# Gated recurrence: one product for both directions of a level, keys merged by token bit

**Profile.** One profiled execution on the slowest core, in us unless ns is written; L12 is line 12 of the kernel. 1 busy time (PEld: TensorE's weight loads), 2 busy tenths in 40 slices (PEclk: granted clock), 3 DMA queues, 4 the chain that ended last, 5 costly groups with the idle time before them and its releaser, 6 DMA issues.

```text
span 2154.5 us, 22485 instructions
## 1 busy us (share of the span) xinstructions
PE 2040.5 (95%) x9478; PEld 1068.7 (50%) x9478; DVE 728.5 (34%) x1230; ACT 303.8 (14%) x662; POOL 153.3 (7%) x200
## 2 busy tenths in 40 slices
PE   5999999999999999999989999998989999999998
PEld 4654468856453333333333333333378898643333
DVE  2476858244121111111111111111169543342213
ACT  2111130121121111100110011110034121020000
POOL 3023420010000000000000000000020100010100
PEclk8999999999999999999999999999999999999999
DMA  9888610231858999999999999999942211749995
GB/s 372 322 343 309 267 49 23 68 119 58 305 219 352 429 428 428 427 427 428 428 427 427 427 428 427 428 428 427 394 131 93 103 40 72 308 191 421 420 421 226
DMA packets 92507, 648.58 MB, mean 301 GB/s; under 512 B 9384, under 2 KB 14880, under 8 KB 48336
## 3 DMA queue, kind: packets, MB, share of 16 engines
q1 hardware_dynamic: 87952, 640.37, 72.5%
q0 software_dynamic: 4448, 6.67, 1.1%
HBM read 645.92 MB, written 1.10 MB: 300 GB/s over the span
## 4 chain that ended last, share of the span: by engine, by line
PE 79%; DMA 15%; DVE 2%; ACT 2%; issue 1%; SPq 0%; POOL 0%; DVEq 0%; POOLq 0%; ACTq 0%
PE ps L219 32%; PE ps L1770 14%; PE ps L1799 8%; DMA sb<-in_w_gate_up 7%; DMA sb<-in_w_down 6%; PE ps L2710 5%; PE ps L1486 5%; PE ps L2734 3%; PE ps L1753 2%; PE ps L639 2%; PE ps L224 2%; PE ps L2229 1%; DMA sb<-in_w_mod 1%; PE ps L656 1%; PE ps L764 1%
## 5 line engine op out<-in xcount | busy, mean ns | idle before, releaser
L219 PE MATMUL ps<-sb 128*128 128x128 f32 (+7 forms) x3514 | 743.1, 373 | 17.6 <-ACT sb L1859 7.7
L219 PEld LDWEIGHTS ps<-sb 128*128 128x128 f32 (+1 forms) x3514 | 524.6, 189 | 228.9 <-issue 185.4
L1770 PE MATMUL ps<-sb 128*64 128x512 f32 x2048 | 450.3, 596 | 3.7 <-DMA sb<-in_w_gate_up 3.3
L1770 PEld LDWEIGHTS ps<-sb 128*64 128x64 f32 x2048 | 144.1, 137 | 307.0 <-issue 292.5
L1799 PE MATMUL ps<-sb 128*64 128x512 f32 x1024 | 233.2, 611 | 44.9 <-DMA sb<-in_w_down 21.9
L1893 DVE TENSOR_SCALAR sb<-ps 128x512 f32<-128x512 f32 x32 | 33.6, 1048 | 476.7 <-PE ps L1770 476.7
L1799 PEld LDWEIGHTS ps<-sb 128*64 128x64 f32 x1024 | 87.3, 140 | 179.9 <-issue 179.9
L1497 DVE TENSOR_TENSOR sb<-ps,sb 128x512 f32<-128x512 f32 x64 | 44.2, 691 | 377.7 <-PE ps L1799 289.4
L1859 ACT COPY sb<-ps 128x512 f32<-128x512 f32 x32 | 18.7, 585 | 791.4 <-PE ps L224 791.4
L1486 PE MATMUL ps<-sb 128*128 128x512 f32 x256 | 115.4, 593 | 2.0 <-DVE sb L1497 2.0
L2710 PE MATMUL ps<-sb 128*64 128x512 f32 x512 | 112.8, 593 | 2.2 <-issue 2.2
(11 more groups left out here) (375 smaller groups left out, 1232.8 us busy)
## 6 DMA issues: line engine op xcount, KB each, us to landing
sb<-in_w_gate_up SPq DMA_DIRECT2D x128, 2048.0 KB, 24.0
sb<-in_w_down SPq DMA_DIRECT2D x62, 2048.0 KB, 26.2
sb<-in_w_in SPq DMA_DIRECT2D x24, 2048.0 KB, 8.2
sb<-in_w1e SPq DMA_DIRECT2D x32, 1024.0 KB, 17.3
sb<-in_w3e SPq DMA_DIRECT2D x32, 1024.0 KB, 19.0
sb<-in_w2e SPq DMA_DIRECT2D x32, 1024.0 KB, 21.8
sb<-in_w_ada SPq DMA_DIRECT2D x24, 1024.0 KB, 7.8
sb<-in_w_mod SPq DMA_DIRECT2D x16, 1024.0 KB, 10.7
```

Source lines behind the costliest of these rows:

```text
L219: last = te.matmul(o, l, r, start=i == 0, stop=i == len(pairs) - 1)
L1770: last = te.matmul(ps[64 * h:64 * h + 64, 512 * c:512 * c + 512], xg[k][:, t, 64 * m:64 * m + 64], w[:, at:at + 512], start=False, stop=t ...
```

**Timings so far.**

- time, median of 3 runs: 2162.28 us (2159.06 to 2163.48)
- span of the profiled execution: 2154.5 us
- PE busy: 2040.5 us (95%)
- DVE busy: 728.5 us (34%)
- ACT busy: 303.8 us (14%)
- L639 first and last start: 306.8 us, 379.8 us

**Task.**

```python
def hgrn2_chunk_scan(q, k, v, log_f, s0):
    ...
    def step(state, inp):
        qc, kc, vc, gc = inp
        cum = jnp.cumsum(gc, axis=2)
        o_inter = jnp.einsum('bhtk,bhkv->bhtv', qc * jnp.exp(cum), state)
        rel = cum[:, :, :, None, :] - cum[:, :, None, :, :]
        decay = jnp.where(lower_tri, jnp.exp(jnp.minimum(rel, 0.0)), 0.0)
        att = jnp.einsum('bhtk,bhtsk,bhsk->bhts', qc, decay, kc)
        o_intra = jnp.einsum('bhts,bhsv->bhtv', att, vc)
        ...
def hgrn2_gates(z, lb):
    ...
    f = lb + (1.0 - lb) * jax.nn.sigmoid(z.astype(jnp.float32))
    return (1.0 - f).reshape(b, n, HG_HEADS, HG_DK), jnp.log(f).reshape(b, n, HG_HEADS, HG_DK)
...
    o_lf, _ = hgrn2_chunk_scan(q_l, kf_l, v_l, gf_l, s_cf)
    o_lb, _ = hgrn2_chunk_scan(flip(q_l), flip(kb_l), flip(v_l), flip(gb_l), s_cb)
    y_hg_lat = hgrn2_readout(o_lf + flip(o_lb), lat[6], hg_norm_g)
...
```

**Patch.**

- `KM` holds, for each token, the key of the direction in which it acts at this level: the forward one where bit l is 0, the backward one where it is 1. ScalarE writes it for levels 0 to 6, as one instruction for a group and level. `KM` lies in the buffer of `ks`, which the diagonal products `dg` read.
- One product for each head and token half then serves both directions: `KM` as weights against 128 queries, read alternately in runs of B from the two direction arrays of `QF` (whose order is swapped).
- VectorE updates keys, queries and totals of both directions in one instruction each, the keys first, and the masked copies come after the updates.
- The copies of levels 5 and 6 move to ScalarE, as copies of row and column blocks, four for a token half at level 5 and two at level 6.
- The first keys 1-f (`KG`) are formed by VectorE and no longer by ScalarE; one set of ScalarE copies (`scalar_late(5)`) and the gate tanh move in its order.

```diff
...
         qin, ckv = P1.take(2, 768), P1.take(4, 256)
         krT, kr2 = P1.take(512), P1.take(512)
         qh = P1.take(8, 256)
+        FL0 = P1.at
         fl, fc = P1.take(2, 8, 256), P1.take(2, 8, 256)
         vh = P1.take(4, 1024)
         st = P1.take(2, 8, 128)
...
         kgt = P1.take(4, 512)
         gss = [P1.take(8, 256) for _ in range(2)]
         P2 = Arena(sb, SC0 + 4096 + 2 * 768 + 1024 + 1024 + 2048 + 4096, MODTOP)
+        QF0 = P2.at
         QF = P2.take(2, 8, 256)
         P2.take(4096)
         P2.take(2, 8, 128)
+        KG0 = P2.at
         KG = P2.take(2, 8, 256)
+        TT0 = P2.at
         tt_ = P2.take(2, 8, 128)
         AT = P2.take(2, 8, 128)
         ks = sb[:, SC0 + 4096:SC0 + 6144].rearrange("p (h t) -> p h t", t=256)
+        KM = ks
         oh = qh.rearrange("p h t -> p (h t)").rearrange("p (i h v) -> p i h v", i=2, v=128)
         AC_ = fl[:, :, 4:8, :].rearrange("p d h t -> p d (h t)").rearrange("p d (h t) -> p d h t", t=128)
         P3 = Arena(sb, SC0 + 4096 + 1536 + 1024 + 1024 + 2048, MODTOP)
...
         mix1 += [("xt", 0, 0, 1), ("wo", 1, 1), ("xt", 0, 1, 0), ("lg", 0, 0), ("xt", 0, 1, 1), ("lg", 0, 1)]
         bank.lay([2, 3, 4, 5, 6, 7], mix1)
         bank.lay([0, 1], [("g", c, i) for c in range(2) for i in range(2)])
+
+        def by_bit(base, B, at, n):
+            step = 2048 + B
+            v = sb[:, base + at:base + at + 2 * step].rearrange("p (e m) -> p e m", m=step)
+            return v[:, :, 0:2 * B * n].rearrange("p e (n two b) -> p e n two b", two=2, b=B)[:, :, :, 0, :]
 
         def two(v):
             return v.rearrange("p (t n) -> p t n", t=2)
...
                     last.then_inc(is_full(("dg", g, i)), 1)
             gate_blocks = [(c, i) for c in range(2) for i in range(2)]
             gw = []
-            te.wait_ge(s["KG"], 2)
             for l in range(8):
                 B = 1 << l
                 for g in range(2):
+                    if l < 7:
+                        te.wait_ge(s["KM"], 2 * l + g + 1)
                     if l:
                         te.wait_ge(s["hg_up"], 2 * (l - 1) + g + 1)
                     for i in range(2):
                         if l < 7:
                             o = opened(("lv", l, g, i))
-                            ov = o.rearrange("p (h n e b) -> p h n e b", h=4, e=2, b=B)
                             for hh in range(4):
                                 h = 4 * g + hh
-                                for d in range(2):
-                                    q = QF[:, d, h, 128 * i:128 * i + 128].rearrange("p (n e b) -> p n e b", e=2, b=B)
-                                    last = te.matmul(ov[:, hh, :, 1 - d, :], KG[:, d, h, 128 * i:128 * i + 128],
-                                                     q[:, :, 1 - d, :], start=True, stop=True)
+                                q = by_bit(QF0, B, 256 * h + 128 * i, 64 // B).rearrange("p e n b -> p n e b")
+                                last = mm(o[:, 128 * hh:128 * hh + 128], [(KM[:, h, 128 * i:128 * i + 128], q)])
                             last.then_inc(is_full(("lv", l, g, i)), 1)
                         else:
                             d = i
...
                             for hh in range(4):
                                 h = 4 * g + hh
                                 last = mm(o[:, 128 * hh:128 * hh + 128],
-                                          [(KG[:, d, h, 128 * d:128 * d + 128], QF[:, d, h, 128 - 128 * d:256 - 128 * d])])
+                                          [(KG[:, d, h, 128 * d:128 * d + 128], QF[:, 1 - d, h, 128 - 128 * d:256 - 128 * d])])
                             last.then_inc(is_full(("ac", g, d)), 1)
                     c, i = gate_blocks[(2 * l + g) // 4]
                     if l % 2 == 0 and g == 0:
...
                         tk = slice(128 * i, 128 * i + 128)
                         last = mm(o[:, 128 * hh:128 * hh + 128],
                                   [(AT[:, i, h, :], vh[:, i, hv]), (AC_[:, 1 - i, h, :], vh[:, 1 - i, hv]),
-                                   (QF[:, 0, h, tk], st[:, 0, h, :]), (QF[:, 1, h, tk], st[:, 1, h, :])])
+                                   (QF[:, 1, h, tk], st[:, 0, h, :]), (QF[:, 0, h, tk], st[:, 1, h, :])])
                     last.then_inc(is_full(("o", i, g)), 1)
             te.wait_ge(s["qn"], 2)
             for t in range(6):
...
                 ac.copy(kgt[:, n % 4, :], o).then_inc(is_read(("kgt", d, hg, hp)), 1)
                 if n and n % 2 == 0:
                     scalar_state(*steps[n - 1][0:2])
-            ac.wait_ge(*full_at(("st", 1, 1)))
-            for d in range(2):
-                ac.activation(KG[:, d], fl[:, d], ACT.Identity, bias=1.0, scale=-1.0).then_inc(s["KG"], 1)
             scalar_state(1, 1)
-            scalar_late(5)
+
+            def merged_keys(base, l, g, bias, scale):
+                B = 1 << l
+                k = KM[:, 4 * g:4 * g + 4, :].rearrange("p h t -> p (h t)").rearrange("p (n e b) -> p e n b", e=2, b=B)
+                ac.activation(k, by_bit(base, B, 1024 * g, 512 // B), ACT.Identity, bias=bias, scale=scale).then_inc(s["KM"], 1)
+
+            for g in range(2):
+                ac.wait_ge(*full_at(("dg", g, 1)))
+                merged_keys(FL0, 0, g, 1.0, -1.0)
             for g in range(2):
                 for i in range(2):
                     o = filled(ac, ("dg", g, i))
...
                 o = filled(ac, ("g", c, i))
                 ac.activation(yh[:, i, 512 * c:512 * c + 512], o, ACT.Tanh, scale=0.5).then_inc(s["gt"], 1)
 
+            def scalar_keys(l, g):
+                ac.wait_ge(s["hg_k"], 2 * (l - 1) + g + 1)
+                merged_keys(KG0, l, g, 0.0, 1.0)
+
+            def scalar_level(l, g):
+                B = 1 << l
+                for i in range(2):
+                    o = four(filled(ac, ("lv", l, g, i)))
+                    ac.wait_ge(*read_at(("lv", 4, g, i)))
+                    for k in range(128 // B):
+                        row, col = slice(k * B, k * B + B), slice((k ^ 1) * B, (k ^ 1) * B + B)
+                        last = ac.copy(AT[row, i, 4 * g:4 * g + 4, col], o[row, :, col])
+                    last.then_inc(is_read(("lv", l, g, i)), 1)
+
+            scalar_keys(1, 0)
+            scalar_keys(1, 1)
+            scalar_late(5)
             ac.wait_ge(s["msum"], 48)
-            scalar_gate_tanh(0, 0)
-            scalar_gate_tanh(0, 1)
+            for l in range(2, 6):
+                for g in range(2):
+                    scalar_keys(l, g)
+                if l % 2 == 0:
+                    scalar_gate_tanh(0, l // 2 - 1)
+            for g in range(2):
+                scalar_keys(6, g)
+                scalar_level(5, g)
             scalar_gate_tanh(1, 0)
+            for g in range(2):
+                scalar_level(6, g)
             for g in range(2):
                 for d in range(2):
                     o = filled(ac, ("ac", g, d))
...
             ve.wait_ge(s["dve"], dv.n)
             ve.tensor_tensor(gs, gs, fc[:, d], MUL).then_inc(s["kg"], 1)
 
-        def hgrn_level(l, g, cur, nxt):
+        def hgrn_level(l, g):
             B = 1 << l
             n = 1024 // (2 * B)
+            (cur, D), (nxt, ND) = ((FL0, 2048), (TT0, 1024)) if l % 2 == 0 else ((TT0, 1024), (FL0, 2048))
+            at = g * (1024 // B)
+
+            def totals(first, step):
+                v = sb[:, cur + first:cur + first + 2 * step].rearrange("p (e m) -> p e m", m=step)
+                return v[:, :, at:at + 2 * n - 1:2].unsqueeze(3).broadcast_to([128, 2, n, B])
+
+            ve.wait_ge(*full_at(("lv", l, g, 1) if l < 7 else ("ac", g, 1)))
+            if l:
+                ve.wait_ge(s["hg_up"], 2 * (l - 1) + g + 1)
+            q, k = by_bit(QF0, B, 1024 * g, n)[:, ::-1], by_bit(KG0, B, 1024 * g, n)
             if l < 7:
+                ve.tensor_tensor(k, k, totals(1, D - 1), MUL).then_inc(s["hg_k"], 1)
+            last = ve.tensor_tensor(q, q, totals(0, D + 1), MUL)
+            if l < 7:
+                last.then_inc(dv.up(), 1)
+                c, t = (sb[:, v:v + 2 * w].rearrange("p (d m) -> p d m", m=w) for v, w in ((cur, D), (nxt, ND)))
+                last = ve.tensor_tensor(t[:, :, g * n:g * n + n], c[:, :, at:at + 2 * n - 1:2], c[:, :, at + 1:at + 2 * n:2], MUL)
+            last.then_inc(s["hg_up"], 1)
+            if l < 5:
                 for i in range(2):
                     o = filled(ve, ("lv", l, g, i))
-                    if l == 0:
-                        ve.wait_ge(*read_at(("dg", 1, 1)))
+                    ve.wait_ge(*read_at(("lv", l - 1, g, i) if l else ("dg", 1, 1)))
                     ve.copy_predicated(AT[:, i, 4 * g:4 * g + 4, :], mask4(M_SYM + l), four(o)) \
                         .then_inc(is_read(("lv", l, g, i)), 1)
-            else:
-                ve.wait_ge(*full_at(("ac", g, 1)))
-            if l:
-                ve.wait_ge(s["hg_up"], 2 * (l - 1) + g + 1)
-            for d in range(2):
```

(27 more changed lines are left out.)

**Predicted.** TensorE bounds the level stage, after the change VectorE in levels 0 to 4: these end at 354.4 us, some 17 us more put the output products near 371.2 instead of 388.9, 17.7 us earlier; 2145 us, between 2136 and 2155.

**After the run.** The edit saved 0.81% of the run time.

The changed kernel takes 2141.8 us (median of 4 runs, 2138.78 to 2145.92), the kernel before 2160.67 us in the same comparison: a ratio of 0.9919, 95% interval 0.9905 to 0.9934, or 18.9 us less.

A forecast was written before the change was run, and what follows sets the result against it.

The forecast's parts named there:

- A product with 64 columns takes as long as one with 128, so half the products take half the time: Level products on TensorE: halving their number takes a group of four heads from 3.52 to 1.78 us.
- VectorE starts near 308.4 us, as it no longer waits for the diagonal copies: Start of the level stage: VectorE no longer waits until 312 us and starts near 308.4.
- At most 24.4 us, part of it lost because VectorE becomes the bound in levels 0 to 4: Level stage: halved products save at most 24.4 us over 14 groups, less what VectorE takes back in levels 0 to 4.
- 46 us of VectorE work in these levels: Both groups of levels 0 to 4, with two gate multiplies: about 46 us of VectorE against 35.5 us of TensorE.
- Levels 5 to 7 are paced by TensorE, about 17 us: Levels 5 to 7: VectorE loses the copies, TensorE paces at 3.55 us a group, some 17 us for three levels.
- All that follows moves up by as much: Everything behind the level stage: starts 17.7 us earlier, as later stages' weights load into buffers this work frees.
- The slower ending, queries read from two arrays at half rate: Level products: they keep 3.52 us and the added hand-over costs time, about 2168 us; chance of slower 0.06.
- The rival's own price: Level stage, slower ending: the added hand-over from VectorE over ScalarE to TensorE costs 0.5 us in each group.

**Why the prediction was right.**

The main cause of the measured 18.9 us is that the level products were halved. With the whole change except the halving the kernel took 2160.55 us, 1.0007 of the kernel before; with the halving alone in the old kernel, the backward keys left out, it took 2147.6 us, 11.4 us less. The two parts do not add up as 0 and 11. The rest of the change, the merged VectorE instructions and the copies moved to ScalarE, is worth nothing while TensorE is the bound, and some 5 us once it no longer is. The trace shows that from the last state products, a mark in front of all that was changed, to the output products: 87.8 us before, 74.1 with the halving alone, 69.2 with all of it.

Step by step, as the prediction had it:

- *A product with 64 columns takes as long as one with 128, so half the products take half the time.* Right from level 2 on: 1.78 us a group instead of 3.52. At level 0 the group takes 2.65 us and at level 1 1.92. The Trainium skill ("TensorE: Matmul & The Clock Gate", section "LDWEIGHTS (loading the stationary operand)") puts a weight load, in ns, at the number of weight columns divided by 1.2, which is 107 ns for 128. The spacing of 110 ns at both widths agrees; the traces' records of a single load are longer (192 ns for the level products before), so that loads which follow every 110 ns overlap in them. No run changed the weight columns of these products.
- *VectorE starts near 308.4 us, as it no longer waits for the diagonal copies.* It waits for the first level products of TensorE instead, and started at 311.33 us, in an execution that was 2.0 us late by then. Behind the mark that is 8.2 us, where 7.3 were forecast and 10.6 measured before. The 0.9 us are the slow products of level 0, 2.65 us instead of 1.78.
- *At most 24.4 us, part of it lost because VectorE becomes the bound in levels 0 to 4.* Right. The chain of the changed kernel runs through VectorE there, without idle time, and with nearly all of its masked copies of these levels cut, the output products started another 4.0 us earlier, with TensorE gapless from the second group of level 2 on.
- *46 us of VectorE work in these levels.* Measured 44.3 us (311.33 to 355.58), but by two errors that in part offset each other. The sum added full durations, while a 1.21 us multiply is followed by the next after 1.13 us: without GpSimd's additions beside it the levels took 40.9 us. And GpSimd's additions, which the change moved into level 1 by moving the ScalarE copies that feed them, cost 3.3 us. The prediction did not see that. It read where the copies went and not what they release, though in the kernel before the same additions made two multiplies of level 0 longer (1.13 and 1.76 us instead of 0.68).
- *Levels 5 to 7 are paced by TensorE, about 17 us.* Measured 16.7 us (355.58 to 372.30). The prediction gave no working for the 17. In the trace it is 2.5 us for a key multiply, ScalarE's merge of it and the hand-over, and then four groups of TensorE, 14.2 us.
- *All that follows moves up by as much.* Right as far as the first expert products, which start 16.6 us earlier, as the output products do. The first of the transfers that bring the experts' weights is issued 16.6 us earlier too (504.5 us instead of 521.1).
- *The slower ending, queries read from two arrays at half rate.* It came in small, where the queries alternate one by one: level 0 took 2.65 us instead of 1.78, level 1 1.92. From level 2 on it is 1.78 us, as for any other 16 instructions of this form. No run shows whether the change between two arrays or the runs of one element are the cause: the kernel before read single elements from one array at level 0 and kept its 3.52 us, but with 64 columns to an instruction, which at this rate would take less than the 110 ns that each has. (The rival's own price, 0.5 us in each of 14 groups, gives 2169 us and not 2168.)

Predicted were 17.7 us for the stage and 2145 us for the kernel; 18.6 us and 2141.8 us came. The mechanism was right. That the sum came out within 1 us is in part luck: the start was 0.9 us later than forecast and VectorE's work 5.1 us shorter, and the collision with GpSimd added 3.3 us that the sum did not have.

How the 5 us of the rest of the change divide can be read from the two traces, though the parts were not run apart. Against the halving alone, VectorE starts 2.3 us earlier (8.2 us behind the mark instead of 10.6). Its levels 0 to 4 take about the same (44.3 and 44.6 us), as the collision with GpSimd, 3.3 us here and 1.5 us there, takes back what the merged instructions save. And from the first work of level 5 to the output products it is 2.3 us less (16.7 instead of 19.0), where the masked copies are off VectorE.

**What to carry to other kernels.**

Before halving the work of the bounding engine, add up what the next engine does in the same stage: it sets how much of the saving arrives, and easing it was worth something here only together with the first step. When an instruction is moved in one engine's order, look up which other engine it releases, and what that one will then run beside. When operands are gathered in runs, look at the shortest run by itself: a price that only one level pays is hidden in a mean over all of them. A leftover wait can be tested by shrinking work that stands behind the hand-over: if the time falls, the sum of work is the bound and not the hand-over.

**What the runs showed of the hardware.**

A TensorE instruction of 128 columns whose moving operand alternates between two arrays takes 166 ns with runs of one float32 element (16 in 2.65 us), 120 ns with runs of two (1.92 us) and 111 ns with longer runs (1.78 us), all at a granted clock of 1.00. The kernel with the halving alone shows the 2.65 us as well.

While GpSimd adds rows of only one partition by 512 elements, VectorE's multiplies with two inputs from the on-chip buffer become 1.1 us longer (2.31 instead of 1.21 us, 1.75 instead of 0.68), and GpSimd's own additions too (2.1 us each, 1.27 us with VectorE out of the way). VectorE's masked copies, whose data come from PSUM, keep their time beside it (1.33 us for two). The Trainium skill ("SBUF — State Buffer", section "SBUF: two separate sides") calls the ports that the two engines share an exclusive lock, held by whichever instruction starts first until it ends. These numbers agree: the loss comes in whole instructions, and not as a slower rate of all of them, since one multiply between the delayed ones took its ordinary 1.21 us. The loss costs nothing where VectorE is not the bound: in the kernel with the halving undone the same multiply took 2.29 us, and the time was that of the kernel before.
